# Two VectorE orders at stage borders and one held GpSimd product in a two-block transformer kernel

**Profiler page.** One profiled execution on the slowest core, in us unless ns is written; L12 is line 12 of the kernel. 1 busy time (PEld: TensorE's weight loads), 2 busy tenths in 40 slices (PEclk: granted clock), 3 DMA queues, 4 the chain that ended last, 5 costly groups with the idle time before them and its releaser, 6 DMA issues.

```text
span 704.7 us, 9237 instructions
## 1 busy us (share of the span) xinstructions
PE 689.8 (98%) x3554; PEld 564.5 (80%) x3554; DVE 519.9 (74%) x803; ACT 363.1 (52%) x627; POOL 59.9 (9%) x95
## 2 busy tenths in 40 slices
PE   8999999999999999999999999999999999999996
PEld 8877777777877888888988888787878888888884
DVE  5886667757887887877767777889868686872943
ACT  6554456566437355434525467556465464642531
POOL 1281101300002000000000030001010000000000
PEclk9999999999999999999999999999999999999999
DMA  8947932225467968684966598673546555485701
GB/s 293 373 150 252 380 106 100 73 107 167 147 224 256 332 223 298 232 302 141 356 236 224 179 271 302 211 265 122 178 132 227 179 184 193 163 298 182 263 34 60
DMA packets 78828, 148.20 MB, mean 210 GB/s; under 512 B 3516, under 2 KB 14064, under 8 KB 78656
## 3 DMA queue, kind: packets, MB, share of 16 engines
q1 hardware_dynamic: 76480, 142.85, 58.9%
q0 software_dynamic: 1744, 4.58, 2.2%
q10 hardware_dynamic: 560, 0.18, 0.1%
HBM read 146.55 MB, written 1.05 MB: 209 GB/s over the span
## 4 chain that ended last, share of the span: by engine, by line
PE 81%; DVE 11%; ACT 4%; DMA 2%; issue 2%; SPq 0%; POOL 0%; ACTq 0%; DVEq 0%
PE bank L525 20%; PE bank L527 20%; PE bank L526 20%; PE bank L553 7%; DVE weights_low L1940 5%; PE bank L555 4%; PE bank L577 2%; DMA raw_weights<-in_w_in 2%; ACT weights_high L1240 2%; ACT rows_c_d L1447 1%; DVE uT L1961 1%; PE bank L1051 1%; PE bank L818 1%; DVE rows_c_d L2177 1%; PE bank L744 1%
## 5 line engine op out<-in xcount | busy, mean ns | idle before, releaser
L1940 DVE TENSOR_TENSOR weights_low<-raw_weights,weights_high 128x1024 fp32r<-128x1024 f32 (+4 forms) x222 | 255.8, 1183 | 67.3 <-ACT weights_high L1240 67.1
L1240 ACT ACTIVATE weights_high<-raw_weights 128x1024 fp32r<-128x1024 f32 (+4 forms) x222 | 217.1, 1016 | 47.9 <-PE bank L527 34.5
L525 PE MATMUL bank<-weights_high,uT 128*128 128x512 f32 (+4 forms) x560 | 219.3, 392 | 3.7 <-DVE weights_low L1940 1.2
L527 PE MATMUL bank<-weights_low,uT 128*128 128x512 f32 (+4 forms) x560 | 210.7, 376 | 0.0
L526 PE MATMUL bank<-weights_high,uT 128*128 128x512 f32 (+4 forms) x560 | 210.1, 375 | 0.0
L525 PEld LDWEIGHTS bank<-weights_high,uT 128*128 128x128 f32 x560 | 105.4, 188 | 27.6 <-issue 7.0
L527 PEld LDWEIGHTS bank<-weights_low,uT 128*128 128x128 f32 x560 | 105.2, 188 | 19.3
L526 PEld LDWEIGHTS bank<-weights_high,uT 128*128 128x128 f32 x560 | 105.6, 189 | 15.9
L525 PE MATMUL bank<-weights_high,hidden_high 128*128 128x512 f32 x216 | 85.6, 396 | 0.0
L526 PE MATMUL bank<-weights_high,hidden_low 128*128 128x512 f32 x216 | 85.2, 395 | 0.0
L527 PE MATMUL bank<-weights_low,hidden_high 128*128 128x512 f32 x216 | 85.2, 394 | 0.0
(11 more groups left out here) (283 smaller groups left out, 619.4 us busy)
## 6 DMA issues: line engine op xcount, KB each, us to landing
raw_weights<-in_w_ff SPq DMA_DIRECT2D x32, 1024.0 KB, 5.3
raw_weights<-in_w_in SPq DMA_DIRECT2D x24, 1024.0 KB, 6.4
raw_weights<-in_w_ada SPq DMA_DIRECT2D x24, 1024.0 KB, 5.2
raw_weights<-in_w_gate SPq DMA_DIRECT2D x10, 1024.0 KB, 7.4
raw_weights<-in_w_up SPq DMA_DIRECT2D x10, 1024.0 KB, 7.6
raw_weights<-in_w_down SPq DMA_DIRECT2D x10, 1024.0 KB, 6.6
raw_weights<-in_w_out SPq DMA_DIRECT2D x8, 1024.0 KB, 5.0
raw_weights<-in_w_in SPq DMA_DIRECT2D x4, 528.0 KB, 6.1
```

The costliest lines, as they stand in the source:

```text
L525: te.matmul(dst, xh, wh, start=u["opens"] and j == 0, stop=False)
L527: last = te.matmul(dst, xh, wl, start=False, stop=u["closes"] and j == u["kn"] - 1)
L1240: sc.activation(high[:, at, 0:u["kn"] * u["n"]].rearrange("p (k n) -> p k n", k=u["kn"]), W.view(u["slab"])[:, u["at"]:u["at"] + u["kn"], ...
L1940: v.tensor_tensor(l, W.view(u["slab"])[:, u["at"]:u["at"] + u["kn"], :], h.bitcast(F32), ALU.subtract).then_inc(unit_low, 1)
```

**Timings so far.**

| what | value |
|---|---|
| median of three runs | 705.02 us |
| profiled execution: its time / span | 706.05 us / 704.7 us |
| TensorE matmuls (PE) busy | 689.8 us (98%) |
| VectorE (DVE) busy | 519.9 us (74%) |
| ScalarE (ACT) busy | 363.1 us (52%) |
| GpSimd (POOL) busy | 59.9 us (9%) |
| granted TensorE clock, mean | 0.999 |
| 486 to 500 us: PE / DVE busy | 12.51 / 13.66 of 14 us |
| 510 to 524 us: PE / DVE busy | 12.81 / 7.71 of 14 us |

**Task.**

```python
# block 1, differential attention: two score maps per head, then a norm over each head
a = p[:, :, 0] - lam * p[:, :, 1]
y_a = rms_norm(einsum(a, v), diff_subln_g) * (1 - lam_init)

# block 2, mixer: four heads, two scan directions, and a multi-scale pooling beside them
hm = h_fwd + h_bwd
hm = hm * rsqrt(mean(hm * hm) + EPS) * g_head
y_a = sigmoid(o) * hm                       # "gated" heads
y_b = einsum(pooled - u, w_pool) * pool_scale
x = x + gt1 * (concat(y_a, y_b) @ w_out)
# block 2, feed-forward
h = rmsnorm(x, g_ffn) * (1 + sc2) + sh2
x = x + gt2 * (square(relu(h @ w_ff1)) @ w_ff2)
```

**Change tried.** On ScalarE, `pooled_high(0)` and `square_heads(3)` come before one more weight unit. On VectorE, two spare low parts move behind `pools_scaled(1)` and `head_out(7)`, the two `mean_squares` and `low_pooled(0)` come earlier, and `gated(0)` and `low_pooled(1)` come before the last units; `out2_variance(1)` moves from behind one low part to before it. On GpSimd, the product of the second tile in the differential branch waits until the weights of item 12 are done (the last differential item is 7).

```diff
@@ scalar_program, "o2" @@
             tanh_o(0)
-            advance(chunk, 1)
             pooled_high(0)
+            square_heads(3)
+            advance(chunk, 1)
             ada_high(9)
-            square_heads(3)
             finish(chunk)
@@ vector_program, "o2" @@
             ada_row(9, 6)
+            mean_squares(0, slice(0, H2 - 1))
             pools_scaled(0)
             head_out(6)
             lows()
             advance(chunk, 1)
             ada_row(9, 7)
-            lows(SPARE_UNITS - 1)
-            advance(chunk, 1)
+            lows()
             pools_scaled(1)
             head_out(7)
-            advance(chunk, 1)
-            mean_squares(0, slice(0, H2 - 1))
-            gains(0)
+            lows(SPARE_UNITS - 2)
             low_pooled(0)
             mean_squares(1, slice(H2 - 1, H2))
-            finish(chunk)
+            advance(chunk, 1)
+            gains(0)
             gated(0)
+            advance(chunk, 1)
             low_pooled(1)
+            finish(chunk)
@@ vector_program, after "w_out2_0" @@
             split_u(("ffn2", 0, 1), 0, 4)
+            out2_variance(1)
             lows()
@@ vector_program, "ff1_0" @@
             advance(chunk, 1)
-            out2_variance(1)
             scale_ffn2(1)
@@ gpsimd_program, products of the differential branch @@
                 taken(("o_diff", q))
+                if q == NT - 1:
+                    pool.wait_ge(weights_done, max(LAST_DIFF) + 6)
                 gp_.tensor_tensor(heads(pj[:, q, O_DQ:O_DQ + DIFF_W]), ...
```

More of the change, by code:

```diff
@@ L1800, in scalar_program @@
             tanh_o(0)
+            pooled_high(0)
+            square_heads(3)
             advance(chunk, 1)
-            pooled_high(0)
             ada_high(9)
-            square_heads(3)
             finish(chunk)
@@ L2652, in vector_program @@
             ada_row(9, 7)
-            lows(SPARE_UNITS - 1)
-            advance(chunk, 1)
+            lows()
             pools_scaled(1)
             head_out(7)
-            advance(chunk, 1)
-            mean_squares(0, slice(0, H2 - 1))
-            gains(0)
+            lows(SPARE_UNITS - 2)
             low_pooled(0)
             mean_squares(1, slice(H2 - 1, H2))
+            advance(chunk, 1)
+            gains(0)
+            gated(0)
+            advance(chunk, 1)
+            low_pooled(1)
             finish(chunk)
-            gated(0)
-            low_pooled(1)
             def gated_added(name, h, t, ada, n_added):
```

**Estimate beforehand.** TensorE, busy for 98% of the span, was taken to bound the kernel, so only its waits could be won. The terms -0.6 + 0.85 - 1.0 = -0.75 us gave 704.3 us, range 702.8 to 705.7 us.

**Effect.** Run time stayed within half a per cent, up by 0.19%.

The changed kernel took 707.09 us against 705.36 us before (medians of 22 executions each). The ratio is 1.0019 with a 95% interval of 1.0011 to 1.0027: 1.3 us slower, where 0.75 us faster was forecast.

What follows compares the result with a forecast made beforehand.

Steps and rivals of the forecast that it cites:

- the held product: Differential head: holding GpSimd's second product lets two weightings finish about a microsecond earlier; TensorE's wait goes, gain 0.6 us.
- the earlier variance: Second tile's variance ahead of the low part: it comes 1.1 us sooner, TensorE's wait for the scaled row goes, gain 1.0 us.
- The border: Before the mixer's output projection: TensorE's 1.1 us wait moves to the gating, which a new VectorE gap delays; cost 0.85 us.
- The way in which it was said to end slower: VectorE's new gap grows to 1.5 us, holding up the last head, and the held product's 0.6 us is lost: about 705.5 us.

**Why the prediction was wrong.**

**The main cause.** The forecast was 0.75 us faster, and the kernel became 1.3 us slower. The forecast treated TensorE's waits as costing their own length. At the mixer's border TensorE stood still for 1.1 and 0.4 us before the change. With the new order it reaches the second tile's gated transposes 1.0 us earlier while their input comes 1.1 us later, so one stop of 2.1 us stands there, and behind that stop TensorE's granted clock falls from 1.00 to 0.50 (2.4 to 1.2 GHz) in many executions. In a traced one it stood at 0.50 from 497.5 to 500.5 us, matmuls started 0.43 instead of 0.23 us apart, and the next 32 matmuls took 8.48 us instead of 6.90: 1.58 us lost. In 28 of 44 executions of kernels with this order the mean clock was 0.996 or lower; in 75 executions of kernels in which TensorE does not stand still that long, before among them, it never was. With the new order at the mixer's border alone, without the held product and the earlier variance, the kernel took 707.92 us, 2.2 us over before; with those two alone it took 704.14 us, 1.2 us under before, and no execution of 11 showed a fall. With the changed kernel's order kept and seven unused products put into the 2.1 us, no execution of 12 showed a fall, where 6 of 12 did without them; the kernel took 705.87 us instead of 706.62 and was not measurably slower than before. Taking 28 / 44 of 1.58 us as an estimate gives 1.0 us; with the 0.13 us that the altered stretches add up to in a trace without the fall that is 1.1 us, inside the measured 0.8 to 1.9 us. So, as an estimate, of the 2.1 us between forecast and measurement 1.0 is the clock, 0.8 the variance and 0.3 the border's delay (both below).

The Trainium skill, "TensorE: Matmul & The Clock Gate", section "HAM oscillation — how this bites in real kernels", says that a wait between groups of matmuls can drop TensorE to its lower clock, so that the next group starts slowly, and speaks of longer gaps than this one. The trace agrees in kind, with 0.50 behind a stop of 2.1 us, and shows that a shorter gap can be enough; the same stop in another execution was not followed by a fall.

**The border: the path was right, its price was not.** The step was that TensorE arrives earlier and waits at the gating instead, since VectorE has no gap until it ends, and that a new gap of 0.85 us delays the gating: cost 0.85 us. Measured: gaps of 0.80 and 0.27 us on VectorE, and 1.1 us more for TensorE from about 486 us to the second gated transposes (11.49 us instead of 10.38). The second gap was not foreseen; VectorE stopped for 0.27 us between two small operations of the last head, and why is not shown. With one low part moved back into the first gap the stretch fell to 10.57 us. The wait that the step wanted removed, 1.1 us for the first tile's pooled low part, did go, but a wait of 0.8 us for the second tile's took its place, since TensorE now came to that one early as well. The step that failed is what followed from it: that TensorE "waits there instead" was priced at the delay alone, and no rival gave the longer stop a price in clock.

**The held product: right.** The step was that two weightings lose about a microsecond to GpSimd's product and TensorE 0.6 us. They went from 1.93 to 0.73 us, TensorE's wait vanished, and its time between about 36 and 130 us shrank by 0.76 us. It did not come back later: the next 356 us were no longer than before.

**The earlier variance: the mechanism was right and its size wrong.** The step was that the scaled row comes 1.1 us sooner and gives 1.0 us. It gave 0.2 us. GpSimd's inverse square root, 0.56 us before, took 1.47 us: VectorE goes from the variance straight to the low part that used to stand ahead of it, and the two now run at the same time. That is the term that the sum had wrong: it took GpSimd's step as costing the same wherever it stands. With that low part put behind the scaling instead, it took 0.55 us again, though 0.4 us of wait for the low part itself appeared. The Trainium skill, "SBUF — State Buffer", section "Who interferes with whom", has it that a VectorE instruction with two inputs in SBUF contends with a GpSimd instruction that reads SBUF. This pair agrees, 1.46 us beside the low part against 0.55 without it.

**The range.** By its own terms, with the variance at 0.2 and the border at 1.1, the forecast would have been 705.0 - 0.6 + 1.1 - 0.2 = 705.3 us, no change. The rest is about the 1.0 us that the estimate above gives to the clock. The way in which it was said to end slower, a VectorE gap of 1.5 us and a held product that wins nothing, did not come: the gaps were 0.80 and 0.27 us and the product won its 0.76. Its price of 705.5 us had no clock in it either.

What stays open: why the clock fell in only 3 of 11 executions of the kernel whose low part was moved back into VectorE's gap, where the stop of 2.1 us was the same but the 0.8 us stop ahead of it was gone. These ran on another chip than the last 22 of the 44 counted above. It may be chance, the sum of the stops or the chip.

**What to carry to other kernels.**

When an order removes a short wait of TensorE ahead of a dependence that VectorE still meets at the same time, the time won is waited for there, on top of what stands there already. Work out how long that one stop becomes, since a stop of 2.1 us was followed in 28 of 44 executions by a fall of the clock, which cost 1.6 us in the two traces that show it, where stops of 1.1 and 0.4 us cost only their length. Look also at which tile a wait is for: two waits with one name, 1.1 us before and 0.8 us after, were for different tiles here. A small GpSimd operation moved ahead of a VectorE tensor operation still runs beside it, so ask what it overlaps after the move. And read the clock of many executions: a single trace can be one that was spared.

**What the runs showed of the hardware.**

The fall of the clock was not fixed for a program: the same kernel kept 1.00 up to its last matmul in one trace and fell to 0.50 at 497 us in another, with the same stop of 2.11 us ahead. Nor did it come at a fixed place behind the stop: in one trace the matmuls were slow from the first transposes on (1.07 us for four instead of 0.65), in another only 1.3 us later.

Unused products on TensorE kept its clock: with 1.73 us of them in the wait it fell in 0 of 12 executions, without them in 6 of 12, the runs being made side by side. The medians were 705.87 and 706.62 us, a difference that their spread leaves uncertain.

GpSimd's inverse square root of 128x1 took 0.55 us alone and 1.46 us beside a VectorE operation of 128x1024 with two inputs.

All kernels, the one before too, spread over about 2 us with no fall of the clock: of 33 executions of before, 18 took between 704.58 and 705.60 us and 15 between 706.02 and 706.99. Traces show two places where such a difference can arise: the first 36 us took 36.63 us in the trace of before and 34.94 to 36.16 in the others, and in the trace of the mixer's order alone the part from 524 us on took 174.84 us instead of 173.43. There nothing waits longer: from about 540 to 607 us matmuls started 0.1766 us apart on average instead of 0.1733, at a granted clock of 1.00. What causes either was not tried.
